# A two-block transformer kernel: weight splits, modulation sums and normalisation passes rearranged between layers

## The chip, the cores and the metric

The kernel runs on one core of one Trainium2 chip. The metric is the device time of one execution in microseconds (us), the median of several runs. A profile is one execution with the hardware profiler on; its span runs from the first instruction to the last. Engines are named as the profile does: PE (TensorE matrix products), PEld (its weight loads), DVE (VectorE), ACT (ScalarE), POOL (GpSimd), SP (SyncE, which issues the large loads).

## The reference

The input is 256 tokens of 1024 values in float32. The first block has four layers. Each projects the tokens, runs causal attention with 16 heads (latent attention in layers 1 and 4, a sliding window in layer 2, forget gates in layer 3), gates the result, projects it back and normalises:

```python
for i in range(DEPTH):                      # 4 layers
    y = branch_i(x)                         # in-projection, attention, gate, out-projection
    x = _layernorm(DEEPNORM_ALPHA * x + y, ln_g[i], ln_b[i])
```

The second block modulates by a vector that depends on `c` alone, mixes the tokens by pooling and attention, and ends in a product-key expert layer:

```python
mod = silu(c) @ w_ada + b_ada               # 6 rows of 1024
shift1, scale1, gate1, shift2, scale2, gate2 = split(mod, 6)
h = rmsnorm(x, norm_mix_g) * (1 + scale1) + shift1
x = x + gate1 * (merged(h) @ w_out)         # pooling and attention branches, merged by gates
h2 = rmsnorm(x, norm_ffn_g) * (1 + scale2) + shift2
x = x + gate2 * peer_ffn(h2)                # 16384 experts, all computed as two dense products
return rmsnorm(x, norm_final_g)
```

## The kernel before, in words

**Products in three parts.** Every float32 weight and activation is split into a high part and a rest, both in the matrix format fp32r, and each product is made of three matmuls (high by high, rest by high, high by rest; `parts_product`, L703 to L707). Weights come as one stream of pieces of 128x1024 (two tiles of depth by 512 columns). SP loads a piece into one of four places of `raw`; ACT copies it to `w_hi` (`split_piece`, L1198); DVE subtracts to get `w_lo` (`split_rest`, L1509, called by `split_next` and `split_ahead`), and raises the counter `piece_lo`. PE waits for that counter before each piece (`take_piece`); SP waits for it before it reloads the place in `raw`. `w_hi` and `w_lo` are rings of four places, which PE frees with `piece_used`.

**A layer's end.** The out-projection makes 256 tokens by 1024 columns, as three units: `out[0]`, the left 512 columns of both token blocks of 128; `out[1]`, the right half of block 0; `out[2]`, the right half of block 1 (`project_closing`). The last two use the same four pieces, so pieces are only freed in `out[2]`. DVE adds each unit to the residual (L1572), takes moments (`bn_stats` L1698 and L1746, `bn_aggr` L1699), ACT takes the root of the variance (`deviation`, L1290), DVE inverts it (`inverse_root`, L1687) and makes the two passes of the layer norm in halves of 512 columns (L1717, L1719). PE turns the normalised block (transposes, L782) into PSUM, and ACT and DVE split it into `xT_hi` (L1246) and `xT_lo` (L1543), the operands of the next layer.

**A layer's start.** `open_layer` turns block 0, then runs `ada_rows` (L821: three float32 matmuls of a 128-column matrix of ones by 512 columns, which sum a third of a modulation row over partitions), then `project_opening`: the first four pieces against block 0, with block 1's turns put before the fourth, and then the same four pieces against block 1. So the fourth product waits for the second pass over block 1 and for the fourth split.

I call the five places where one projection gives way to a normalisation and the next projection **seams**: A, B and C after layers 1 to 3, D after layer 4 (where a modulation follows the layer norm, `modulate_block`, L1731 and L1733), and E after the second block's out-projection (modulation alone).

**The order on each engine is written out by hand.** On DVE, `close_layer` runs: `out[0]`, moments, block 0 of `out[1]` with moments (`take_block`), norm of block 0, one split, `out[2]` with moments (`take_block`), in seam D the modulation of block 0 and the norm of block 1, then the rests of block 0's turns, two more splits, norm of block 1 (in D its modulation), one split, the rests of block 1's turns. ACT's splits run four pieces ahead of use. POOL gates the attention heads, and after that waits for ACT's copies of the three modulation sums (L1246 with a 1x512 destination), stores them (L656), loads the next layer's norm weights once `ln_used` is raised, and prepares the next layer's sums and masks. POOL's own elementwise work is in L580, L586 (gating), L599 to L605 (rotary embedding) and L631 (masks).

Of the kernel before, what the change touches and what calls it, by code (L numbers as in the profile page):

```python
# [14 lines left out]
F32 = mybir.dt.float32  # L15
# [7 lines left out]
P = 128  # L23
# [155 lines left out]
def build(nc, x_in, stream, table_in, bands_in, ln_in, mla_norm_in, sinks_in, wf_in, bf_in, c_in, bada_in, g2_in,  # L179
          pool_w_in, pool_scale_in, aug_in, keys_in, x_spill, mod_rows, out):  # L180
    n_chunks = stream.shape[0]
    with ExitStack() as ctx:
# [81 lines left out]

        moba = dict(mod=cut(0, 6, D), h=cut(6144, B, D), u=cut(8192, B, AW), q=cut(9216, B, AW), k=cut(10240, B, AW),
# [26 lines left out]

        x_end, gate2, final_gain, y_end = cut(2048, B, D), cut(4096, D), cut(5120, D), cut(6144, B, D)
# [50 lines left out]
        def ada_units():  # L344

            return [Unit(plan, "own", [t[0:1] for t in ada_sum[0:2]], [("act", "copy")] * 2, pair=2),
                    Unit(plan, "own", [ada_sum[2][0:1]], [("act", "copy")], pair=3)]
# [107 lines left out]
        hot_ready, g_full, g_taken = sem("hot_ready"), sem("g_full"), sem("g_taken")  # L455
        rms_ready, half_ready, root_ready, gained = sem("rms_ready"), sem("half_ready"), sem("root_ready"), sem("gained")
# [99 lines left out]
        def _(pool):  # L556
# [59 lines left out]
            for l in range(DEPTH):  # L616
# [31 lines left out]
                if l == DEPTH - 1:  # L648
                    load(moba["mod"][:, 0:3].rearrange("p a n -> p (a n)"), rows(mod_rows[0, 0:3 * D]), mod_loaded)
                    load(gain, rows(g2_in[0]), g2_loaded)  # L650
                    load(moba["pw"], pool_w_in, moba_loaded)
                    load(moba["ps"], pool_scale_in, moba_loaded)
                for i in range(ADA_UNITS):
                    n = ADA_UNITS * l + i
                    wait_put(pool, [layers[l]["ada"][i // 2]])
                    pool.dma_start(mod_rows[:, n * COLS:(n + 1) * COLS], ada_sum[i][0:1]).then_inc(mod_stored, 16)  # L656
# [18 lines left out]

            pool.wait_ge(x_ready, 1)
# [9 lines left out]
        def _(pe):  # L686
# [497 lines left out]
        def _(act):  # L1184
# [32 lines left out]
            def evacuate_only(unit):  # L1217
                for part, (engine, how) in enumerate(unit.how):
# [12 lines left out]
                    if how == "pool_scale":  # L1231
                        act.wait_ge(moba_loaded, 48)
                        for t in range(2):
                            ins = act.activation(xT_hi[:, dst[0] + t], bank_of(unit, part)[:, t * S:(t + 1) * S], ACT.Copy,
                                                 scale=moba["ps"][:, dst[0] + t:dst[0] + t + 1])
                        ins.then_inc(evac_act, 1)
                        continue
                    n = int(np.prod(dst.shape[1:]))
# [53 lines left out]
            def mean_square(b):  # L1292

                link(act.activation(moba["h"][:, b], x_tok[:, b], ACT.Square, accum_out=small[:, 8 + b:9 + b]))
                act.activation(small[:, 40 + b:41 + b], small[:, 8 + b:9 + b], ACT.Sqrt, bias=small[:, 5:6],
                               scale=1.0 / D).then_inc(dev_ready, 1)
# [11 lines left out]
            for L in layers:  # L1308
# [61 lines left out]
                deviation(l, 0)  # L1370
                for n in range(1, RING):
                    pieces_behind(L["out"], n)
                if l == DEPTH - 1:
                    act.wait_ge(x_half, 4 * l + 2)
                    mean_square(0)
                    deviation(l, 1)
                    pieces_behind(L["out"], RING)
                    for u in L["next"][0:2]:
                        evacuate_only(u)
                    act.wait_ge(x_half, 4 * l + 4)  # L1380
                    mean_square(1)
                else:
                    for u in L["next"][0:2]:
                        evacuate_only(u)
                    deviation(l, 1)
                    pieces_behind(L["out"], RING)
                for u in L["ada"]:
                    evacuate_only(u)
                for u in L["next"][2:4]:
# [12 lines left out]
            root_table()  # L1402
            wait_put(act, M["out"][1:2])
            mean_square(0)
            for n in range(1, RING):
# [4 lines left out]
            mean_square(1)  # L1410
# [78 lines left out]
        def _(dve):  # L1489
# [22 lines left out]
            def split_next():  # L1512

                dve.wait_ge(piece_hi, done[0] + 1)
# [178 lines left out]
            def take_block(l, b):  # L1693

                u = layers[l]["out"][1 + b]
                evacuate_only(u)
                wait_put(dve, [u])
# [3 lines left out]
            def pair_of_operations(first, second, signal):  # L1701
# [9 lines left out]
            def norm_block(l, b):  # L1711

                inverse_root(small[:, b:b + 1], small[:, 2 + b:3 + b])
# [4 lines left out]
                                                       op0=ALU.subtract, op1=ALU.mult),  # L1718
                    lambda c: dve.scalar_tensor_tensor(out=x[:, c], in0=x[:, c], scalar=small[:, 2 + b:3 + b], in1=ln_gb[:, 1, c],  # L1719
# [6 lines left out]
            def modulate_block(h, scale, shift, b):  # L1726

                inverse_root(small[:, 40 + b:41 + b], small[:, 42 + b:43 + b])
                x = x_tok[:, b]
                pair_of_operations(  # L1730
                    lambda c: dve.scalar_tensor_tensor(out=h[:, b, c], in0=x[:, c], scalar=small[:, 42 + b:43 + b], in1=scale[:, c],  # L1731
                                                       op0=ALU.mult, op1=ALU.mult),
                    lambda c: dve.tensor_tensor(h[:, b, c], h[:, b, c], shift[:, c], ALU.add), h_half)  # L1733

            def close_layer(l):
# [16 lines left out]
                take_block(l, 0)  # L1752
                norm_block(l, 0)
                pieces_behind(out, 1)
                take_block(l, 1)
                if l == DEPTH - 1:
                    dve.wait_ge(x_half, 4 * l + 2)
                    modulate_block(moba["h"], moba["mod"][:, 1], moba["mod"][:, 0], 0)
                    norm_block(l, 1)
                for u in turned[0:2]:  # L1760
                    evacuate_only(u)
                pieces_behind(out, 3)
                if l == DEPTH - 1:
                    dve.wait_ge(x_half, 4 * l + 4)
# [3 lines left out]
                else:  # L1768
                    norm_block(l, 1)
                    dve.wait_ge(x_half, 4 * l + 4)  # L1770
# [143 lines left out]
            out = M["out"]  # L1914
            split_ahead(out[0].pieces_done - 1)
            evacuate_only(out[0])
            split_ahead(out[0].pieces_done)
            dve.wait_ge(g2_loaded, 32)
            dve.wait_ge(mod_loaded, 32)
            gain_scale(moba["mod"][:, 4])  # L1920
            evacuate_only(out[1])
            wait_put(dve, out[0:2])
            modulate_block(peer["h"], moba["mod"][:, 4], moba["mod"][:, 3], 0)
# [5 lines left out]
            modulate_block(peer["h"], moba["mod"][:, 4], moba["mod"][:, 3], 1)  # L1929
# [294 lines left out]
```

## Time and profile before

| What | Value |
|---|---|
| median of 3 runs | 1639.48 us (1636.59 to 1642.1) |
| the profiled execution, its own time | 1634.95 us |
| its span | 1633.2 us |
| PE busy | 1551.2 us (95% of the span) |
| DVE busy | 1132.4 us (69%) |
| ACT busy | 812.6 us (50%) |
| POOL busy | 105.8 us (6%) |
| mean granted clock of PE | 0.986 of full speed |

A row of a timeline gives the start in us, the length in us, the engine, the line, the operation, what it writes and reads, and how many equal instructions were merged (x2). Square brackets hold the idle time before it and what ended that. Lengths of consecutive instructions overlap a little, so two in a row take less than twice the length of one.

### The profile page before, as it was taken

To read this page: it belongs to the slowest core of one execution; us is meant where nothing else is said; L and a number is where in the kernel's file an instruction comes from. 1 tells how busy PE (TensorE), PEld (TensorE's weight loads), DVE (VectorE), ACT (ScalarE), POOL (GpSimd) and SP (SyncE) were. 2 spreads that over 40 slices of the span, in tenths; PEclk is the share of its full clock that TensorE was granted. 3 is DMA by queue.
4 is the path that set the end of the run, shared out by engine and by line. 5 is a ranking of instruction groups with operands and counts; after the bars stand their busy time and mean duration, and the time that the engine had idled before them with its cause. 6 is when DMAs were issued, how large, how long until landed. Compare 5 with 4: busy or idle time off the path is not lost.

```text
span 1633.2 us, 30962 instructions
## 1 busy us (share of the span) xinstructions
PE 1551.2 (95%) x10657; PEld 1339.6 (82%) x10658; DVE 1132.4 (69%) x2580; ACT 812.6 (50%) x1362; POOL 105.8 (6%) x132
## 2 busy tenths in 40 slices
PE   6999999999999989997999999999999999999997
PEld 5867877896777768766999999999998777778886
DVE  3656555656666485447569996888888999965555
ACT  3665454456547545444356765443344444445554
POOL 1120600100013100000000000000000000000000
PEclk9999999999999999989999999999999999999999
DMA  6543653656355556424534556444444544465552
GB/s 239 170 159 118 225 172 131 216 190 228 129 189 189 199 176 233 150 75 155 187 134 170 180 167 206 159 162 155 154 157 151 167 161 160 167 206 193 193 193 103
DMA packets 78214, 280.40 MB, mean 172 GB/s; under 512 B 9376, under 2 KB 11456, under 8 KB 76864
## 3 DMA queue, kind: packets, MB, share of 16 engines
q1 hardware_dynamic: 74176, 261.97, 48.0%
q0 software_dynamic: 3968, 17.52, 3.0%
q8 instruction: 41, 0.67, 0.2%
q14 instruction: 29, 0.24, 0.0%
HBM read 277.31 MB, written 2.14 MB: 171 GB/s over the span
## 4 chain that ended last, share of the span: by engine, by line
PE 81%; DVE 13%; ACT 3%; issue 2%; DMA 0%; POOL 0%; ACTq 0%; DVEq 0%; POOLq 0%
PE banks L705 23%; PE banks L706 22%; PE banks L707 22%; DVE w_lo L1509 5%; PE banks L1122 3%; PE banks L890 2%; PE banks L849 2%; PE banks L788 1%; PE banks L810 1%; PE banks L900 1%; PE banks L899 1%; DVE arena L1993 1%; PE banks L898 1%; ACT w_hi L1198 1%; DVE arena L1989 1%
## 5 line engine op out<-in xcount | busy, mean ns | idle before, releaser
L1509 DVE TENSOR_TENSOR w_lo<-raw,w_hi 128x1024 fp32r<-128x1024 f32 x456 | 549.1, 1208 | 313.6 <-ACT w_hi L1198 309.3
L1198 ACT ACTIVATE w_hi<-raw 128x1024 fp32r<-128x1024 f32 x456 | 474.1, 1043 | 574.3 <-PE banks L707 557.9
L705 PE MATMUL banks<-w_hi,xT_hi 128*128 128x512 f32 (+2 forms) x1140 | 452.8, 397 | 20.4 <-DVE w_lo L1509 10.2
L707 PE MATMUL banks<-w_hi,xT_lo 128*128 128x512 f32 (+2 forms) x1140 | 442.4, 388 | 0.0
L706 PE MATMUL banks<-w_lo,xT_hi 128*128 128x512 f32 (+2 forms) x1140 | 442.0, 388 | 0.0
L705 PE MATMUL banks<-xT_hi,w_hi 128*128 128x256 f32 x1360 | 391.7, 288 | 4.4 <-DVE w_lo L1509 1.7
L706 PE MATMUL banks<-xT_lo,w_hi 128*128 128x256 f32 x1360 | 385.8, 284 | 0.0
L707 PE MATMUL banks<-xT_hi,w_lo 128*128 128x256 f32 x1360 | 385.5, 283 | 0.0
L705 PEld LDWEIGHTS banks<-w_hi,xT_hi 128*128 128x128 f32 x1140 | 216.6, 190 | 67.1 <-ACT xT_hi L1246 8.3
L705 PEld LDWEIGHTS banks<-xT_hi,w_hi 128*128 128x128 f32 x1360 | 261.5, 192 | 5.8 <-issue 3.8
L706 PEld LDWEIGHTS banks<-xT_lo,w_hi 128*128 128x128 f32 x1360 | 262.0, 193 | 0.1
L707 PEld LDWEIGHTS banks<-xT_hi,w_lo 128*128 128x128 f32 x1360 | 261.6, 192 | 0.0
L707 PEld LDWEIGHTS banks<-w_hi,xT_lo 128*128 128x128 f32 x1140 | 216.2, 190 | 45.0
L706 PEld LDWEIGHTS banks<-w_lo,xT_hi 128*128 128x128 f32 x1140 | 217.0, 190 | 40.4 <-issue 0.2
L2055 DVE TENSOR_TENSOR scratch<-scratch 128x256 bf16<-128x256 bf16 x384 | 88.3, 286 | 0.0
L1246 ACT ACTIVATE arena<-banks 128x512 f32<-128x512 f32 (+3 forms) x80 | 45.0, 584 | 59.6 <-PE banks L707 38.5
L1122 PEld LDWEIGHTS banks<-scratch 128*128 128x128 bf16 x1536 | 53.7, 98 | 20.8 <-issue 16.7
L1122 PE MATMUL banks<-scratch 128*128 128x64 bf16 x1536 | 69.2, 194 | 1.1 <-DVE scratch L2055 1.1
L2062 DVE TENSOR_TENSOR arena<-arena,banks 128x256 f32 (+1 forms) x128 | 53.6, 419 | 23.3 <-PE banks L1122 22.9
L1266 ACT ACTIVATE scratch<-scratch,neg_max 128x128 f32<-128x128 f32 (+1 forms) x144 | 63.5, 444 | 1.5 <-DVE neg_max L1626 1.5
L1279 ACT ACTIVATE scratch<-banks 128x384 f32<-128x384 f32 x72 | 35.1, 488 | 52.1 <-PE banks L890 51.9
L890 PEld LDWEIGHTS banks<-kept,scratch 128*128 128x128 f32 x216 | 22.9, 142 | 43.3 <-ACT scratch L1266 26.3
(204 smaller groups left out, 1347.5 us busy)
## 6 DMA issues: line engine op xcount, KB each, us to landing
raw<-stream SPq DMA_DIRECT2D x490, 512.0 KB, 3.5
arena<-ln_in POOLq DMA_DIRECT2D x4, 1024.0 KB, 5.0
arena<-x_spill POOLq DMA_DIRECT2D x3, 1024.0 KB, 9.9
arena<-mod_rows POOLq DMA_DIRECT2D x2, 1536.0 KB, 9.1
raw<-stream SPq DMA_DIRECT2D x6, 256.0 KB, 3.8
arena<-g_in POOLq DMA_DIRECT2D x3, 512.0 KB, 10.4
raw<-stream SPq DMA_DIRECT2D x8, 160.0 KB, 2.4
arena<-bands_in POOLq DMA_DIRECT2D x1, 1024.0 KB, 6.9
```

The source lines that it names most:

```text
L705: pe.matmul(out, stationary[0], moving[0], start=first, stop=False, **k)
L706: pe.matmul(out, stationary[0], moving[1], start=False, stop=False, **k)
L707: return pe.matmul(out, stationary[1], moving[0], start=False, stop=last, **k)
L890: mm = pe.transpose(banks[:, 6 + g % 2, c * P:(c + 1) * P], probs[:, g % 2, c * P:(c + 1) * P], ident)
L1122: mm = pe.matmul(banks[:, 4 + s % 2, t * HALF:(t + 1) * HALF], hot2[:, s % 2, t // 2, :, t % 2], hot1[:, s % 2, part, t // 2, :, t % 2], s ...
L1198: act.activation(part(w_hi[:, s]), part(half_raw(s)), ACT.Copy).then_inc(piece_hi, 1)
L1246: act.activation(dst, src, fn).then_inc(evac_act, 1)
L1266: ins = act.activation(probs[:, g % 2, lo:hi], s_sb[:, g % 2, lo:hi], ACT.Exp, scale=-1.0, bias=neg_max[:, g % 4, b:b + 1], accum_out=row_ ...
L1279: act.activation(probsT[:, g % 2], banks[:, 6 + g % 2, 0:384], ACT.Copy).then_inc(probsT_ready, 1)
L1509: dve.tensor_tensor(part(w_lo[:, s]), part(half_raw(s)), part(w_hi[:, s].bitcast(F32)), ALU.subtract).then_inc(piece_lo, 1)
L2055: ins = dve.tensor_tensor(hot1[:, s % 2, part], match1, picks[2 + part].broadcast_to(mine), ALU.mult)
L2062: dve.tensor_tensor(mine, mine, banks[:, 4 + s % 2, 0:GT * HALF].rearrange("p (t n) -> p n t", t=GT), ALU.mult).then_inc(g_taken, 1)
```

## The change

Four things change. (1) Of the next layer's first four weight pieces, POOL makes the `w_lo` of the last three in seams A to C and of all four in seam D, in turn with DVE through `piece_lo`. (2) `ada_rows` uses 32 columns of ones instead of 128 and puts its three products in different column groups of PE, so each sum lands on another group of partitions; ACT copies it from there and POOL stores it from there. (3) DVE takes `out[2]` and the rests of block 0's turns before the moments of block 1, and in seam D before its norm. ACT's order in the seams follows. (4) Each pair of passes is reordered so that the first pass doesn't need the root: in the layer norm the inverse is taken between the passes; in the modulation the first pass multiplies by the scale, the second multiplies by the root and adds the shift. The mean square is taken in halves of 512 columns. In seam E, POOL makes one of the four first passes, `gain_scale` moves ahead of `out[0]`, and two first passes run before `out[1]`.

```diff
+        by_pool = [[L["out"][-1].pieces_done + n for n in range(0 if L is layers[-1] else 1, RING)] for L in layers]
...
@@ POOL, after gate_heads(l) and, in layer 4, four loads
+                for n in by_pool[l]:
+                    pool.wait_ge(piece_hi, n + 1)
+                    pool.wait_ge(piece_lo, n)
+                    pool.tensor_tensor(w_lo[:, n % RING], half_raw(n % RING), w_hi[:, n % RING].bitcast(F32),
+                                       ALU.subtract).then_inc(piece_lo, 1)
...
+            pool.wait_ge(scale_ready, 1)
+            wait_put(pool, M["out"][2:3])
+            pool.tensor_tensor(peer["h"][:, 1, COLS:D], x_tok[:, 1, COLS:D], moba["mod"][:, 4, COLS:D], ALU.mult).then_inc(h_scaled, 1)
             pool.wait_ge(x_ready, 1)
             pool.dma_start(x_spill, x_tok).then_inc(spilled, 16)
@@ PE, ada_rows
-                    mm = pe.matmul(banks[:, 4 + i], const("ones")[:, 0:P], ada_sum[i], start=True, stop=True)
+                    mm = pe.matmul(banks[32 * i:32 * (i + 1), 4 + i], const("ones")[:, 0:32], ada_sum[i], start=True, stop=True,
+                                   tile_position=(0, 32 * i))
@@ ACT
-            def mean_square(b):
-                link(act.activation(moba["h"][:, b], x_tok[:, b], ACT.Square, accum_out=small[:, 8 + b:9 + b]))
...
+            def square_half(b, half):
+                c = slice(half * COLS, (half + 1) * COLS)
+                link(act.activation(squares[:, b, c], x_tok[:, b, c], ACT.Square, accum_out=small[:, 48 + 2 * b + half:49 + 2 * b + half]))
...
                 root_table()
-                deviation(l, 0)
-                for n in range(1, RING):
-                    pieces_behind(L["out"], n)
                 if l == DEPTH - 1:
...
+                    pieces_behind(L["out"], 1)
+                    deviation(l, 0)
+                    pieces_behind(L["out"], 2)
+                    square_normed(0)
                 else:
...
+                    deviation(l, 0)
+                pieces_behind(L["out"], RING - 1)
+                for u in L["next"][0:2]:
+                    evacuate_only(u)
+                pieces_behind(L["out"], RING)
+                deviation(l, 1)
                 for u in L["ada"]:
                     evacuate_only(u)
+                if l == DEPTH - 1:
+                    square_normed(1)
@@ DVE, split_next
+                if any(done[0] in pieces for pieces in by_pool):
+                    done[0] += 1
+                    return
+                if any(done[0] - 1 in pieces for pieces in by_pool):
+                    dve.wait_ge(piece_lo, done[0])
@@ DVE, pair_of_operations, norm_block, modulate_block
                 for half in range(2):
                     note(first(slice(half * COLS, (half + 1) * COLS)))
                     placed.append(order[0])
+                inverse_root(*root)
                 for half in range(2):
...
-                    lambda c: dve.scalar_tensor_tensor(out=h[:, b, c], in0=x[:, c], scalar=small[:, 42 + b:43 + b], in1=scale[:, c],
-                                                       op0=ALU.mult, op1=ALU.mult),
-                    lambda c: dve.tensor_tensor(h[:, b, c], h[:, b, c], shift[:, c], ALU.add), h_half)
+                    lambda c: dve.tensor_tensor(h[:, b, c], x[:, c], scale[:, c], ALU.mult),
+                    (small[:, 40 + b:41 + b], small[:, 42 + b:43 + b]),
+                    lambda c: dve.scalar_tensor_tensor(out=h[:, b, c], in0=h[:, b, c], scalar=small[:, 42 + b:43 + b], in1=shift[:, c],
+                                                       op0=ALU.mult, op1=ALU.add), h_half)
@@ DVE, close_layer
-                take_block(l, 0)
+                evacuate_only(out[1])
+                moments(l, 0)
                 norm_block(l, 0)
                 pieces_behind(out, 1)
-                take_block(l, 1)
                 if l == DEPTH - 1:
                     dve.wait_ge(x_half, 4 * l + 2)
                     modulate_block(moba["h"], moba["mod"][:, 1], moba["mod"][:, 0], 0)
-                    norm_block(l, 1)
+                evacuate_only(out[2])
                 for u in turned[0:2]:
                     evacuate_only(u)
-                pieces_behind(out, 3)
+                moments(l, 1)
+                norm_block(l, 1)
+                dve.wait_ge(x_half, 4 * l + 4)
                 if l == DEPTH - 1:
...
                     modulate_block(moba["h"], moba["mod"][:, 1], moba["mod"][:, 0], 1)
...
```

## Rows read from the trace of the kernel before

**Rows 1.** Waits of PE: who it waited for; us in total, times, longest us.

```profile
PE banks L705 <- DVE w_lo L1509: 11.9, 7, 5.1
PE banks L782 <- DVE arena L1733: 9.3, 2, 4.8
```

**Rows 2.** Timeline of PE in seam A (start, length, [idle before <- what ended it]).

```profile
156.98 1.03 PE L782 MATMUL banks<-kept,arena 128*128 128x128 f32 x8
157.85 2.74 PE L821 MATMUL banks<-arena 128*128 128x512 f32 x6
160.29 0.53 PE L705 MATMUL banks<-w_hi,xT_hi 128*128 128x512 f32 x1
...
165.14 1.32 PE L782 MATMUL banks<-kept,arena 128*128 128x128 f32 x8 [0.29 <-DVE arena L1719]
167.18 0.50 PE L705 MATMUL banks<-w_hi,xT_hi 128*128 128x512 f32 x1 [0.72 <-DVE w_lo L1509]
```

**Rows 3.** Timeline of DVE in seam A.

```profile
153.83 0.16 DVE L1687 RECIPROCAL small<-small 128x1 f32<-128x1 f32 x1 [0.36 <-ACT small L1290]
...
156.68 1.22 DVE L1509 TENSOR_TENSOR w_lo<-raw,w_hi 128x1024 fp32r<-128x1024 f32 x1
...
159.39 1.24 DVE L1543 TENSOR_TENSOR xT_lo<-banks,xT_hi 128x512 fp32r<-128x512 f32 x2
160.55 2.35 DVE L1509 TENSOR_TENSOR w_lo<-raw,w_hi 128x1024 fp32r<-128x1024 f32 x2
...
164.34 1.41 DVE L1719 SCALAR_TENSOR_TENSOR arena<-arena,small 128x512 f32<-128x512 f32 x2
165.90 1.23 DVE L1509 TENSOR_TENSOR w_lo<-raw,w_hi 128x1024 fp32r<-128x1024 f32 x1
```

**Rows 4.** The chain that ended last, layer 1's attention: four products in column groups.

```profile
106.71 0.99 PE banks L810 x8
```

**Rows 5.** Groups of POOL's instructions by form (count, busy us, mean ns).

```profile
L586 POOL TENSOR_TENSOR arena<-arena 128x512 f32<-128x512 f32 x9 | 11.4, 1271 | 118.0 <-DVE arena L1640 118.0
...
L580 POOL TENSOR_TENSOR arena<-arena 128x128 f32<-128x128 f32 x4 | 1.7, 456 | 5.0 <-DVE arena L1640 5.0
```

**Rows 6.** Timelines of POOL and then DVE in layer 1's rotary embedding.

```profile
79.63 0.73 POOL L601 TENSOR_TENSOR arena<-arena 128x256 f32<-128x256 f32 x1
80.33 1.73 POOL L602 TENSOR_TENSOR arena<-arena 128x256 f32<-128x256 f32 x1
...
79.90 1.55 DVE L1509 TENSOR_TENSOR w_lo<-raw,w_hi 128x1024 fp32r<-128x1024 f32 x1 [0.88 <-ACT w_hi L1198]
```

**Rows 7.** Timeline of POOL in seam A: its stores of the modulation sums.

```profile
162.27 1.51 POOL L656 DMA_DIRECT2D mod_rows<-arena  x3 [28.09 <-ACT arena L1246]
```

**Rows 8.** Timelines of DVE and PE in seam D.

```profile
581.73 0.16 DVE L1687 RECIPROCAL small<-small 128x1 f32<-128x1 f32 x1 [0.36 <-ACT small L1290]
...
589.51 1.97 PE L782 MATMUL banks<-kept,arena 128*128 128x128 f32 x8 [4.82 <-DVE arena L1733]
591.27 4.52 PE L821 MATMUL banks<-arena 128*128 128x512 f32 x6
...
600.62 0.50 PE L705 MATMUL banks<-w_hi,xT_hi 128*128 128x512 f32 x1
```

**Rows 9.** Stretches of 2 us in seam D (busy us by engine, granted clock, DMA share, GB/s).

```profile
588.00:590.00 2.00, 0.49 (x3) 0.49 (x4) 2.00 (x5) 0.65 (x1) 0.00 (x0) 0.51 0.20 80
...
594.00:596.00 2.00, 2.00 (x6) 0.96 (x5) 2.00 (x3) 1.46 (x5) 0.00 (x0) 0.79 0.00 0
```

**Rows 10.** Timelines of ACT and PE in seam E.

```profile
770.94 1.06 ACT L1294 ACTIVATE arena<-arena 128x1024 f32<-128x1024 f32 x1
...
774.72 1.97 PE L782 MATMUL banks<-kept,arena 128*128 128x128 f32 x8 [4.43 <-DVE arena L1733]
```

**Rows 11.** Timeline of PE before the second block's out-projection.

```profile
743.29 1.97 PE L788 MATMUL banks<-kept,arena 128*128 128x128 f32 x16 [3.09 <-DVEq L1911]
```

More of the change, by code:

```diff
@@ L291, in build @@
         g_rest = scratch[:, 1152:1408]
+        squares = cut(8192, B, D)
         x_end, gate2, final_gain, y_end = cut(2048, B, D), cut(4096, D), cut(5120, D), cut(6144, B, D)
@@ L344, in ada_units @@
         def ada_units():
-            return [Unit(plan, "own", [t[0:1] for t in ada_sum[0:2]], [("act", "copy")] * 2, pair=2),
-                    Unit(plan, "own", [ada_sum[2][0:1]], [("act", "copy")], pair=3)]
+            return [Unit(plan, "own", [row_of(0), row_of(1)], [("act", "row")] * 2, pair=2),
+                    Unit(plan, "own", [row_of(2)], [("act", "row")], pair=3)]
         layers = []
@@ L1237, in evacuate_only @@
                         continue
+                    if how == "row":
+                        i = 2 * (unit.pair - PAIRS) + part
+                        act.activation(dst, bank_of(unit, part)[32 * i:32 * i + 1], ACT.Copy).then_inc(evac_act, 1)
+                        continue
                     n = int(np.prod(dst.shape[1:]))
@@ L1402, in _ @@
             root_table()
+            wait_put(act, M["out"][0:1])
+            for b in range(B):
+                square_half(b, 0)
+            pieces_behind(M["out"], 1)
             wait_put(act, M["out"][1:2])
-            mean_square(0)
-            for n in range(1, RING):
+            square_half(0, 1)
+            for n in range(2, RING):
                 pieces_behind(M["out"], n)
@@ L1691, in pieces_behind, with moments, pair_of_operations @@
                 split_ahead(closing[-1].pieces_done - RING + n)
[L1693 to L1697, printed above, removed]
+            def moments(l, b):
+                wait_put(dve, layers[l]["out"][1 + b:2 + b])
                 link(dve.bn_stats(stats[:, b, 1], x_tok[:, b, COLS:D]))
                 dve.bn_aggr(mean_var[:, b], stats[:, b].rearrange("p a n -> p (a n)")).then_inc(var_ready, 1)
-            def pair_of_operations(first, second, signal):
+                dve.wait_ge(var_ready, B * l + b + 1)
+            def pair_of_operations(first, root, second, signal):
                 placed = []
@@ L1917, in _, with scaled, rooted @@
             split_ahead(out[0].pieces_done)
-            dve.wait_ge(g2_loaded, 32)
-            dve.wait_ge(mod_loaded, 32)
-            gain_scale(moba["mod"][:, 4])
+            wait_put(dve, out[0:1])
+            left, right = slice(0, COLS), slice(COLS, D)
+            def scaled(b, c):
+                note(dve.tensor_tensor(peer["h"][:, b, c], x_tok[:, b, c], moba["mod"][:, 4, c], ALU.mult))
+            def rooted(b):
+                settle()
+                inverse_root(small[:, 40 + b:41 + b], small[:, 42 + b:43 + b])
+                if b:
+                    dve.wait_ge(h_scaled, 1)
+                for c in (left, right):
+                    dve.scalar_tensor_tensor(out=peer["h"][:, b, c], in0=peer["h"][:, b, c], scalar=small[:, 42 + b:43 + b],
+                                             in1=moba["mod"][:, 3, c], op0=ALU.mult, op1=ALU.add).then_inc(h_half, 1)
+            for b in range(B):
+                scaled(b, left)
             evacuate_only(out[1])
-            wait_put(dve, out[0:2])
-            modulate_block(peer["h"], moba["mod"][:, 4], moba["mod"][:, 3], 0)
+            wait_put(dve, out[1:2])
+            scaled(0, right)
+            rooted(0)
             evacuate_only(out[2])
```

44 lines of the change are left out of this document (21 added, 23 removed).

## The prediction

> **What bounds the kernel now.** I read the waits of PE first, because PE sets the end: its largest waits inside the work are for VectorE's `w_lo` and for the modulation's last pass [rows 1], and the second of these occurs only in seams D and E. Then I read seam A on PE [rows 2]. Little is lost there: block 0's turns follow the closing products at once, the modulation sums take 157.85 to 160.3, three products run, then PE stands 0.29 us before block 1's turns and 0.72 us before the fourth product, which starts at 167.18. That instant is the mark of seams A, B and C (B and C repeat the pattern). VectorE shows why [rows 3]: from 153.5 it is never idle, and its order (norm of block 0, a split, moments, rests, two splits, norm of block 1, a split) ends in exactly the two things PE waits for. In D PE stands 4.82 us and its fourth product starts at 600.62 [rows 8]; in E it stands 4.43 us [rows 10]. So the path through a seam is VectorE's serial work, and the change takes work off it. The question is what GpSimd costs in exchange.
>
> **The price of a split on GpSimd.** No row shows one. Its multiply of 512 columns takes 1271 ns, of 128 columns 456 ns [rows 5]: 2.12 ns a column, so 1024 columns take 2.36 us, against 1.22 on VectorE [rows 3]. From above, two of 512 columns give 2.54. I take 2.36, since the two forms are of the same operation.
>
> **The two engines hold each other up.** This decides the sum. GpSimd's 256-column operation at 79.63 takes 0.73; the next, issued at 80.33 while VectorE subtracts two SBUF operands, takes 1.73 [rows 6]. VectorE's split at 79.90, begun while GpSimd's was under way, takes 1.55 instead of 1.23 [rows 3, 6]: it could begin only at 80.22, which is 0.59 into GpSimd's 0.73. So whoever has two SBUF operands in hand keeps the other out until 0.14 before its end, and the one that waits comes next. A split on GpSimd would then hold off VectorE for 2.36 - 0.14 = 2.22 us. VectorE's instructions with an operand in PSUM (residual, rests) or with one operand (moments) are not concerned; the passes of norm and modulation have two SBUF operands and are. The Trainium skill (SBUF — State Buffer, section Who interferes with whom) states this as a port pair that is locked for the whole instruction; the trace agrees but for those 0.14. By the page's rule the hold would be 2.36 and the sum below 0.3 higher in each seam, by the rows it is 2.22, and I take the rows.
>
> **Seams A, B, C, worked in A's times.** VectorE's aggregate ends at 153.47, and the wait for the root, 0.36 [rows 3], is covered by the first pass. Two passes of 0.66 each half, the inverse (0.2) and two second passes end at 156.45 instead of 156.7; the split that VectorE keeps ends at 157.6. PE's turns don't come earlier: the closing products end at 157.1. The sums in column groups should cost what four such products cost, 0.99 [rows 4], instead of 2.44 [rows 2]; bounds are that and no saving. They end at 158.9. VectorE takes `out[2]` (0.65) and both rests (1.24 [rows 3]) to 159.5, so the first product starts at 159.0, 1.3 us earlier than 160.29 [rows 2]. That gain is not kept: PE catches up with the splits and with block 1. GpSimd's first split runs 157.7 to 160.06, its second begins at 160.13 and holds to 162.35. VectorE has the moments of block 1 (0.9) at 160.4 and wants its first pass: it waits to 162.35. The first half goes to 163.0; GpSimd's third split, asked for at 162.56, has waited and holds to 165.2; the second half goes to 165.85, the inverse to 166.05, the second passes to 166.7 and 167.4. Before, they ended at 165.75 [rows 3]. Block 1's turns end 0.7 behind that, as in rows 2, and the fourth product starts at 168.1 instead of 167.18: **+0.9 us** each, **+2.7** for three. If VectorE's two halves went ahead of GpSimd's third split it would be +0.7; with 2.54 a split, +1.3; if sums save nothing, the same, as that time is covered by the stand behind it. From below, if nothing is held up: VectorE's passes end at 163.4, GpSimd's third split (157.7 + 3 x 2.43) at 165.0, the fourth product starts there, -2.2 each.
>
> **Queues.** GpSimd is idle for 28.09 us until its stores [rows 7], so the splits start when their operands are there. Behind them wait the three stores (ready at 162.27, now 165.4), the next norm weights, the cleared sums and the masks: some 3 us later, for use in the next attention and the next seam, and nothing on the path waits for them. SP reloads a place in `raw` when the split is done: the four end at 157.6, 160.1, 162.5 and 165.3, where VectorE's ended at 157.9, 161.7, 162.9 and 167.1 [rows 3], so no load is later. Of ACT's work only the order changes, and its fourth copy ends at 159.8, well ahead of GpSimd's third split.
>
> **Seam D.** Here GpSimd makes all four. VectorE's first passes run 581.4 to 582.8 (its aggregate ends at 581.37 [rows 8]). The first split starts when ACT has copied the piece, about 582.2, and holds 582.6 to 584.85; the first second pass goes to 585.5, the second split holds to 587.6, the other half goes to 588.3, where the old kernel was done by 584.6. ACT's half square, by half of the 1.06 [rows 10] and a fixed part about 0.6, its sum and the root take 1.2: 589.5. The third and fourth copies are queued behind them on ACT, so the modulation's first passes are free. Its second passes end at 590.7 and 591.3, and PE turns block 0 at 590.7, 1.2 us later than 589.51 [rows 8]. The sums, 3.96 from 591.27 to 595.23 on the lowered clock, shrink to some 1.5, so the first product is 1 us earlier. The fourth split holds 594.25 to 596.5 and with it the norm of block 1, which is ready at 594.9. Four norm passes (to 599.4), the square, the root and the modulation follow, 602.05; the turns and the fourth product come at 603.3 against 600.62: **+2.7**. From above, with the halves in the other order in front of the modulation, +4.4; from below, with nothing held up, -3.3.
>
> **Seam E.** GpSimd makes one multiply of 1.27 [rows 5], from 770.5 to 771.8, beside the rests, which read PSUM. `out[2]` is no longer behind a modulation (0.5 us earlier), ACT squares half instead of 1024 columns in 1.06 [rows 10] (0.45), and the first pass is done before the root (0.66): turns start at 773.1 instead of 774.72 [rows 10], **-1.6**; from above 0 if GpSimd is late, from below -4 if the clock doesn't fall there.
>
> **Sum.** 2.7 + 2.7 - 1.6 = **+3.8 us**. The profiled execution took 1634.95 us, so the changed one should take 1638.8; it lay 4.5 below the median of the runs, 1639.48, so I forecast **1643.3 us**, with 1639 to 1648 as this case's own range. A measurement of this kernel can tell about 0.3%, 4.9 us, from no change: this counts as no change.
>
> **Rivals.** *Nothing is held up* (or only for moments): VectorE's three splits in each of seams A to C simply disappear from its path. 3 x -2.2 - 3.3 - 1.6 = -11.5 us, **1628 us**. For it: the waits that rows 1 name are all on this path, and rows 6 show holds of small operations only. Against it: all the holds that rows 6 show fit one price. *The clock falls in the new stands* (slower): in A to C PE would stand 0.8 us before the third product and 2.85 us before block 1's turns. After 4.82 us in D PE ran at a granted 0.51, half speed (1.2 of 2.4 GHz), and was back at full speed only within 594 to 596 [rows 9]: from 0.79 there, at 594.8, 5.3 us after its restart [rows 8], which cost 2.6 us. After 3.09 us it had not fallen: the 16 transposes took 1.97 [rows 11], no slower than eight in 1.03 [rows 2]. So it decides between 3.1 and 4.4 us of standing, and the forecast's stand lies just below; half a microsecond more, from a longer split, brings it there. Three falls add 8.0: 3.8 + 8.0 = +11.8, **1651 us**. *The splits aren't taken by GpSimd in time*: its idle time [rows 7] excludes that, and I give it nothing.
>
> **Chances.** The forecast has 0.38 and is within 0.3%. Nothing held up has 0.34 and is faster by over 0.3%: one pair of holds is thin ground for a price that is three times as long. The clock has 0.28 and is slower by over 0.3%. Cases of both signs hold most of the chance, so the range takes both: from 1628 less 3 for E's lower bound, 1625, to 1651 and one for the longer split, 1652.
>
> **What would show it.** Passes at the old L1717 and L1719 of block 1 that take 2 us and more instead of 0.7, next to GpSimd's `w_lo` rows of 2.4 to 2.8, show the hold; passes at 0.7 beside them refute it. The sums' group should take 1 us in A to C. PE should wait for block 1's second pass some 3 us in A, B and C, with a granted clock of 1.0 there if the forecast holds and 0.5 if the second rival does. In D its first stand should grow by 1.2 us, in E shrink by 1.6. The forecast is wrong if the fourth product starts earlier, measured from the closing products, than 10 us after them (167.18 against 157.1).

## The result, and the profile after

The changed kernel is slower: median 1647.53 us (12 runs, 1641.57 to 1655.57) against 1641.26 (12 runs, 1636.59 to 1646.13) for the kernel before on the same chip, a ratio of 1.0041 with a 95% interval of 1.0026 to 1.0057, or +6.7 us by the ratio. A second comparison (e11_after_again below) gave 1.0070 (1.0040 to 1.0099). The forecast was +3.8 us; the range held the time. The profiled execution has a span of 1646.1 us.

To compare seams without what varies between executions, I use three marks. In A to C it is the time from the start of block 0's turns to the start of the fourth product (in A, 156.98 to 167.18 = 10.20 us before [rows 2]). In D it runs from the start of VectorE's aggregate for block 0 to the fourth product, in E from block 0's turns to the next block's first product.

PE's waits in the changed kernel (us in total, times, longest); [rows 1] is their counterpart:

```profile
PE banks L797 <- DVE arena L1769: 9.3, 2, 6.2
PE banks L797 <- DVE arena L1756: 7.4, 3, 2.5
PE banks L797 <- DVE arena L1971: 3.0, 1, 3.0
PE banks L720 <- POOL w_lo L663: 1.9, 3, 0.7
```

The second and the last are new: 2.5 us in each of A, B and C for the second pass of block 1's norm, and a short wait for GpSimd's splits. E's stand fell from 4.43 [rows 10] to 3.0. VectorE and then GpSimd in seam A (start, length), as in [rows 3]:

```profile
157.93 1.29 DVE L1580 TENSOR_TENSOR xT_lo<-banks,xT_hi 128x512 fp32r<-128x512 f32 x2
159.13 0.68 DVE L1733 BATCH_NORM_STATS2 stats<-arena 128x6 f32<-128x512 f32 x1
...
160.09 2.73 DVE L1753 SCALAR_TENSOR_TENSOR arena<-arena,mean_var 128x512 f32<-128x512 f32 x1
162.74 2.86 DVE L1753 SCALAR_TENSOR_TENSOR arena<-arena,mean_var 128x512 f32<-128x512 f32 x1
...
165.71 0.75 DVE L1756 SCALAR_TENSOR_TENSOR arena<-arena,small 128x512 f32<-128x512 f32 x1
...
157.36 2.39 POOL L663 TENSOR_TENSOR w_lo<-raw,w_hi 128x1024 fp32r<-128x1024 f32 x1 [23.58 <-DVE w_lo L1541]
159.89 2.38 POOL L663 TENSOR_TENSOR w_lo<-raw,w_hi 128x1024 fp32r<-128x1024 f32 x1
162.41 2.64 POOL L663 TENSOR_TENSOR w_lo<-raw,w_hi 128x1024 fp32r<-128x1024 f32 x1
```

This is the hold: while GpSimd's instruction runs, VectorE's pass with two SBUF operands does not. The first pass is issued 0.20 us behind GpSimd's second split and takes 2.73 us, the next 2.86, where both together took 1.41. Subtract the 0.75 of an undisturbed pass (165.71): the first could begin at 162.07, 0.20 before GpSimd's end at 162.27, the second at 164.85, 0.20 before 165.05. GpSimd's third split has waited behind the first pass and lasts 2.64. The rests and the moments beside GpSimd's first split are as short as ever. PE in seams A, D and E:

```profile
156.59 1.03 PE L797 MATMUL banks<-kept,arena 128*128 128x128 f32 x8
157.56 1.06 PE L836 MATMUL banks<-arena 128*32 128x512 f32 x6
158.87 0.47 PE L720 MATMUL banks<-w_hi,xT_hi 128*128 128x512 f32 x1 [0.26 <-DVE xT_lo L1580]
...
166.51 1.71 PE L797 MATMUL banks<-kept,arena 128*128 128x128 f32 x8 [2.49 <-DVE arena L1756]
167.88 0.78 PE L720 MATMUL banks<-w_hi,xT_hi 128*128 128x512 f32 x1
...
603.58 1.97 PE L797 MATMUL banks<-kept,arena 128*128 128x128 f32 x8 [6.23 <-DVE arena L1769]
...
614.87 1.97 PE L797 MATMUL banks<-kept,arena 128*128 128x128 f32 x8 [3.02 <-DVE arena L1769]
616.49 0.78 PE L720 MATMUL banks<-w_hi,xT_hi 128*128 128x512 f32 x1
...
788.47 1.96 PE L797 MATMUL banks<-kept,arena 128*128 128x128 f32 x8 [3.00 <-DVE arena L1971]
792.07 0.55 PE L720 MATMUL banks<-xT_hi,w_hi 128*128 128x256 f32 x1 [1.64 <-DVE xT_lo L1580]
```

The sums take 1.06 instead of 2.74, and the first product starts sooner behind the turns; the stand of 2.49 takes all of it back. The turns behind that stand last 1.71 instead of 1.32 and the fourth product 0.78 instead of 0.50: PE's clock has fallen. Stretches of 2 us in seam A (busy us by engine, granted clock, DMA share, GB/s):

```profile
164.00:166.00 2.00, 0.02 (x1) 0.00 (x0) 1.97 (x3) 0.00 (x0) 2.00 (x3) 1.00 0.43 166
166.00:168.00 2.00, 1.48 (x9) 1.25 (x9) 1.22 (x3) 0.60 (x1) 1.03 (x3) 0.82 0.82 265
168.00:170.00 2.00, 2.00 (x7) 1.61 (x6) 1.29 (x2) 0.60 (x1) 0.84 (x3) 0.50 0.63 197
170.00:172.00 2.00, 2.00 (x8) 1.58 (x8) 0.00 (x0) 0.00 (x0) 1.71 (x4) 0.82 0.82 329
```

What is missing from 1.00 in the last three, 2 x (0.18 + 0.50 + 0.18) = 1.7 us of full clock, is lost while PE is busy. B and C look the same, and so does D behind its new second stand.

### The profile page after: what moved, and what is told of

Its sections match the earlier page's. It is cut to its first block, busy times and chain, and to the rows that moved or that the text cites. A ratio compares the mean times of both kernels' runs of the same rounds, so it can differ in the third digit from the quotient of the medians.

```text
span 1646.1 us, 31003 instructions
## 1 busy us (share of the span) xinstructions
PE 1554.3 (94%) x10658; PEld 1341.4 (81%) x10658; DVE 1136.5 (69%) x2566; ACT 815.6 (50%) x1374; POOL 138.9 (8%) x146
## 4 chain that ended last, share of the span: by engine, by line
PE 79%; DVE 13%; ACT 3%; issue 3%; DMA 2%; POOL 0%; ACTq 0%; DVEq 0%; POOLq 0%
PE banks L720 22%; PE banks L722 21%; PE banks L721 21%; DVE w_lo L1541 4%; PE banks L1138 3%; PE banks L906 2%; PE banks L865 2%; PE banks L803 1%; PE banks L825 1%; PE banks L916 1%; PE banks L915 1%; DMA arena<-x_spill 1%; ACT w_hi L1214 1%; DVE arena L2049 1%; PE banks L797 1%
## 5 line engine op out<-in xcount | busy, mean ns | idle before, releaser
L1541 DVE TENSOR_TENSOR w_lo<-raw,w_hi 128x1024 fp32r<-128x1024 f32 (+2 forms) x443 | 533.8, 1209 | 318.2 <-ACT w_hi L1214 314.7
L1266 ACT ACTIVATE arena<-banks 128x512 f32<-128x512 f32 (+1 forms) x68 | 38.8, 586 | 58.6 <-PE banks L722 38.0
```

The source lines that it names most:

```text
L1266: act.activation(dst, src, fn).then_inc(evac_act, 1)
L1541: dve.tensor_tensor(part(w_lo[:, s]), part(half_raw(s)), part(w_hi[:, s].bitcast(F32)), ALU.subtract).then_inc(piece_lo, 1)
```

## The experiments

All were timed in turn with the kernel before on the same chip: e1 to e4 on one, e5 to e7 on one, e8 and e9 on one, e10 and e11 on one. So ratios of runs on different chips are compared only through the kernel before. The marks are read from one profiled execution of each run. "Unread matmuls" are products of data at hand into a free bank that nobody reads: they keep PE busy in a stand and change no result.

| Run | ratio (95% interval) | A, B, C | D | E |
|---|---|---|---|---|
| before | 1 | 10.20, 10.19, 10.18 | 19.46 | 9.18 |
| after | 1.0041 (1.0026 to 1.0057) | 11.29, 11.33, 11.19 | 22.67 | 7.63 |
| e1_vector_splits | 1.0005 (0.9991 to 1.0019) | 10.14, 10.14, 10.26 | 20.19 | 7.33 |
| e2_splits_only | 1.0077 (1.0053 to 1.0100) | 11.48, 11.11, 11.11 | 24.21 | 9.18 |
| e3_fill | 1.0017 (1.0000 to 1.0034) | 10.99, 11.00, 11.20 | 21.52 | 7.19 |
| e4_chunks | 1.0059 (1.0039 to 1.0079) | 12.64, 11.49, 12.09 | 21.06 | 7.50 |
| e5_one_of_four | 0.9952 (0.9933 to 0.9970) | 9.00, 9.00, 9.00 | 18.81 | 7.57 |
| e6_one_and_fill | 0.9945 (0.9928 to 0.9962) | 9.00, 9.00, 9.00 | 18.81 | 7.12 |
| e7_before_fill | 0.9976 (0.9959 to 0.9992) | 10.19, 10.19, 10.19 | 19.47 | 8.67 |
| e8_one_and_more_fill | 0.9957 (0.9936 to 0.9978) | 9.01, 9.01, 9.01 | 18.81 | 7.13 |
| e9_before_one | 0.9987 (0.9960 to 1.0014) | 9.06, 9.06, 9.05 | 19.69 | 9.18 |
| e10_fill_a_to_c | 1.0021 (1.0001 to 1.0041) | 11.00, 10.99, 11.21 | 22.66 | 7.65 |
| e11_after_again | 1.0070 (1.0040 to 1.0099) | 10.99, 11.33, 11.19 | 22.66 | 7.39 |

**e1_vector_splits**: the changed kernel with all splits back on VectorE.

```diff
-        by_pool = [[L["out"][-1].pieces_done + n for n in range(0 if L is layers[-1] else 1, RING)] for L in layers]
+        by_pool = [[] for L in layers]
@@ close_layer, behind the rests of block 0
+                pieces_behind(out, 3)
                 moments(l, 1)
```

> The changed kernel, but VectorE makes all the splits again: one after block 0's norm, two between the rests of block 0's turns and the moments of block 1, the fourth after block 1's norm; everything else as changed. If GpSimd's splits cost the time because they hold VectorE's passes: two passes in seams A to C take 1.4 us again instead of 5.5, the fourth product of seam A comes 1.5 us earlier than in the changed kernel (at 166.4 in its times), PE stands too briefly for the clock to fall, and D loses its holds too: 3 x (1.5 + 1.7 for the fall) + some 4 = 13 us less than the changed kernel, 5 to 7 us below the kernel before. If the cost lies in the other parts (new order, root between the passes, sums in column groups, seam E): about as slow as the changed kernel, 6 us above the kernel before.

VectorE's first passes of block 1 in its seam A:

```profile
162.54 1.41 DVE L1753 SCALAR_TENSOR_TENSOR arena<-arena,mean_var 128x512 f32<-128x512 f32 x2
```

The passes are back to 1.41 a pair and the marks of A to C to those of before, so the whole loss there hangs on GpSimd's splits. The gain over before did not come. With four splits on VectorE its chain through a seam is as long as it was, and the shorter sums, the new order and the pass ahead of the root gain nothing in A to C; D is 0.73 worse, E 1.85 better.

**e2_splits_only**: the kernel before with the `by_pool` lists, GpSimd's splits and the two conditions in `split_next` alone (their diff is that of the change).

> The kernel before with one part of the change alone: GpSimd makes three of the four splits in seams A to C and all four in D; order, roots, sums and seam E are those of before. If the hold is the cost: passes of block 1 of 5 us for two in A to C, a fall of the clock there, and 6 to 14 us above the kernel before, as seam E's gain is missing. If GpSimd's help is a gain that other parts spoil: 5 us or more below the kernel before.

VectorE in its seam A, with GpSimd beside it:

```profile
162.93 5.57 DVE L1729 SCALAR_TENSOR_TENSOR arena<-arena,mean_var 128x512 f32<-128x512 f32 x2
...
160.26 7.68 POOL L658 TENSOR_TENSOR w_lo<-raw,w_hi 128x1024 fp32r<-128x1024 f32 x3 [23.91 <-DVE w_lo L1516]
```

The splits on GpSimd alone make the kernel slower, by 0.77%. Beside them the rest of the change is worth something, but by the marks only in D and E (24.21 against 22.67, 9.18 against 7.63).

**e4_chunks**: each GpSimd split as four instructions of 256 columns.

```diff
-                    pool.tensor_tensor(w_lo[:, n % RING], half_raw(n % RING), w_hi[:, n % RING].bitcast(F32),
-                                       ALU.subtract).then_inc(piece_lo, 1)
+                    for c in range(0, PIECE, PIECE // 4):
+                        cut4 = slice(c, c + PIECE // 4)
+                        ins = pool.tensor_tensor(w_lo[:, n % RING, cut4], half_raw(n % RING)[:, cut4],
+                                                 w_hi[:, n % RING, cut4].bitcast(F32), ALU.subtract)
+                    ins.then_inc(piece_lo, 1)
```

> The changed kernel with each of GpSimd's splits cut into four instructions of 256 columns. If an instruction of GpSimd holds the shared operands as a whole and the waiting engine comes next: a half pass of VectorE waits 0.6 us at most instead of 2.2, so the first two half passes of block 1 end after some 2.7 us instead of 5.5, block 1's turns begin 2 us earlier in seams A to C, and the fourth product then waits for GpSimd's last split, which comes later than before the cut (some 167.5 to 168.2 in the times of the changed kernel's seam A). The stand is cut in two shorter ones, so the clock may not fall: 0 to 7 us less than the changed kernel. If the hold is by amount of data, not by instruction: passes as long as in the changed kernel.

Timelines of seam A: VectorE, GpSimd, PE.

```profile
160.10 1.90 DVE L1756 SCALAR_TENSOR_TENSOR arena<-arena,mean_var 128x512 f32<-128x512 f32 x2
...
162.11 2.15 DVE L1759 SCALAR_TENSOR_TENSOR arena<-arena,small 128x512 f32<-128x512 f32 x2
...
157.36 10.42 POOL L665 TENSOR_TENSOR w_lo<-raw,w_hi 128x256 fp32r<-128x256 f32 x12 [23.57 <-DVE w_lo L1544]
...
164.99 0.77 PE L723 MATMUL banks<-w_hi,xT_hi 128*128 128x512 f32 x1 [3.11 <-POOL w_lo L665]
```

Now VectorE gets in between any two of GpSimd's instructions and loses little (1.90 and 2.15 a pair). GpSimd pays instead, 10.42 for the three where uncut ones took 157.36 to 165.05 = 7.69, and PE waits 3.11 us for it. Some 1.1 of the 2.7 us more is the cutting itself, as twelve instructions of 256 columns at 0.73 [rows 6] come to 8.8. So the hold lasts one instruction, whoever waits comes next, and cutting the work finer only moves the loss to the other engine.

**e5_one_of_four**: GpSimd makes only the second split of each seam, at a place where VectorE reads PSUM or one operand.

```diff
-        by_pool = [[L["out"][-1].pieces_done + n for n in range(0 if L is layers[-1] else 1, RING)] for L in layers]
+        by_pool = [[L["out"][-1].pieces_done + 1] for L in layers]
@@ POOL
                 for n in by_pool[l]:
+                    if l == DEPTH - 1:
+                        pool.wait_ge(h_half, 2)
                     pool.wait_ge(piece_hi, n + 1)
@@ close_layer
                 moments(l, 1)
+                pieces_behind(out, 3)
                 norm_block(l, 1)
```

> The changed kernel with GpSimd making one split of each seam only, the second piece, at a time when VectorE reads PSUM or one operand: in A to C right behind VectorE's own first split, in D once block 0's modulation is done. VectorE makes the third piece after block 1's moments and the fourth after block 1's norm. Hold theory: GpSimd's split takes 2.4 us, all but finished before VectorE's next instruction with two SBUF operands, so passes stay at 0.7 each, and VectorE is spared one split of 1.2 us per seam: against the run with all splits on VectorE (fourth product 10.14 us after block 0's turns) the fourth product comes 1.2 to 1.5 us earlier in A to C (8.7 to 9.0 us after the turns), D's second stand shrinks from 3.42 to some 2.2, and the whole takes 4 to 6 us less than that run, 0.2% to 0.4% below the kernel before. A theory in which GpSimd slows VectorE whatever VectorE reads: residual, rests and moments of 1.3 to 2 us instead of 0.7, and no gain over the kernel before.

VectorE, GpSimd and PE in seam A:

```profile
157.72 0.68 DVE L1611 SCALAR_TENSOR_TENSOR arena<-arena,banks 128x512 f32<-128x512 f32 x1
158.54 1.29 DVE L1582 TENSOR_TENSOR xT_lo<-banks,xT_hi 128x512 fp32r<-128x512 f32 x2
159.75 0.68 DVE L1735 BATCH_NORM_STATS2 stats<-arena 128x6 f32<-128x512 f32 x1
...
161.85 1.41 DVE L1755 SCALAR_TENSOR_TENSOR arena<-arena,mean_var 128x512 f32<-128x512 f32 x2
...
157.98 2.39 POOL L665 TENSOR_TENSOR w_lo<-raw,w_hi 128x1024 fp32r<-128x1024 f32 x1 [23.57 <-DVE w_lo L1543]
...
164.17 1.32 PE L799 MATMUL banks<-kept,arena 128*128 128x128 f32 x8 [0.32 <-DVE arena L1758]
166.21 0.50 PE L722 MATMUL banks<-w_hi,xT_hi 128*128 128x512 f32 x1 [0.72 <-DVE w_lo L1543]
```

The residual, the rests and the moments run beside GpSimd's 2.39 us at their usual 0.68, 1.29 and 0.68, and the mark is 9.00 in all three seams, 1.20 less than before. The Trainium skill (SBUF — State Buffer, section Who interferes with whom) says that a VectorE instruction with at most one SBUF input doesn't contend with GpSimd, outside VectorE's 2-port modes; these rows agree. One expectation missed: D's second stand is 3.53, not 2.2, because its turns and sums for block 0 ran at full clock there (1.06 us for the sums, 1.93 in e1) and it came to the stand sooner. The fourth product there is 1.38 earlier than in e1_vector_splits all the same. By the marks, 3 x 1.19 + 0.65 + 1.61 = 5.8 us less than before, or 0.36%; measured 0.48%, with 0.30% to 0.67%. **This version beats both kernels.**

**e9_before_one**: the kernel before, with only the second split of A to C on GpSimd (the rest of the edit is that of e2).

```diff
+        by_pool = [[L["out"][-1].pieces_done + 1] if L is not layers[-1] else [] for L in layers]
```

> The kernel before, with its order, sums and passes, and only the second split of seams A to C made by GpSimd, beside VectorE's residual, moments and rests. If the gain of the one-of-four run comes from that split alone: passes of 0.7 each, the fourth product 1.0 to 1.2 us earlier in A to C (9.0 to 9.2 us after block 0's turns instead of 10.20), and 3 to 4 us (0.2%) less than the kernel before. If it needs the new order (moments behind the rests) or the shorter sums: the fourth product no more than 0.4 earlier, because PE's sums of 2.44 us or a held pass take the place, and a total within 0.1% of the kernel before.

The mark is 9.06 in all three, 1.14 earlier: by the marks, the gain in A to C needs neither the new order nor the shorter sums. Over three seams that is 3.4 us, 0.2%; the interval of the total holds both that and zero, so the total doesn't show it.

**e3_fill, e10_fill_a_to_c, e11_after_again**: the changed kernel with unread matmuls in its stands (e10 only those of A to C), and the changed kernel itself as partner of e10. The edit of e10, in parts:

```diff
+            def fill(count):
+                for _ in range(count):
+                    pe.matmul(banks[:, 7], const("zeros").bitcast(BF16)[:, 0:P], kept[:, 0:2 * P].bitcast(BF16), start=True, stop=True)
@@ open_layer
-                project_opening(unit, turned, lambda: turn_block(1))
+                def other():
+                    fill(0 if unit is M["u"][0] else 10)
+                    turn_block(1)
+                project_opening(unit, turned, other)
```

> The changed kernel with matrix products that nobody reads put into PE's stands (into a bank of PSUM that is free there): 10 of 512 columns before block 1's turns in seams A to D, 26 before block 0's turns in D, 12 and 6 in E; each should take 0.21 us. It leaves every wait where it is and only keeps PE busy in it. If the falls of the clock are a cost by themselves: the granted clock stays at 1.0 in A to C, where it was 0.5 for 3.4 us (1.7 us lost each), and in D and E: 3 x 1.7 + D 1.7 and 2 to 3 + E 2 = some 10 us less than the changed kernel, about 4 us below the kernel before. If the clock's fall is only a sign of the stand: within 2 us of the changed kernel.

> The changed kernel with 10 unread matmuls before block 1's turns in A, B and C, and none in D and E: it prices the three falls of the clock that the changed kernel shows there, beside the same kernel without them, timed in turn with it. Each fall is 3.4 us at half clock. If PE is the bound in that stretch, it loses 1.7 us in each, 5.1 in all: this kernel 0.3% below the changed one. If other engines cover most of it: less than 0.15% below.

> The changed kernel itself, as the partner of the one filled in A to C on the same chip. By the first comparison 0.26% to 0.57% above the kernel before.

Seam A of e10_fill_a_to_c, stretches of 2 us:

```profile
166.00:168.00 2.00, 1.86 (x12) 1.50 (x13) 1.21 (x3) 1.11 (x2) 0.68 (x2) 1.00 0.64 231
168.00:170.00 2.00, 2.00 (x10) 1.67 (x9) 0.89 (x2) 0.09 (x1) 1.21 (x3) 1.00 0.86 283
170.00:172.00 2.00, 2.00 (x10) 1.65 (x10) 0.54 (x1) 1.46 (x2) 1.42 (x4) 1.00 0.67 252
```

The passes are held as in the changed kernel (the marks stay 0.8 to 1.0 above those of the kernel before), but the clock stays at 1.00, and the kernel is 0.49 points nearer to the kernel before than its partner. Three falls of 1.7 us are 5.1 us, 0.31 points; the two intervals allow that and more. Against the first comparison's 1.0041 it would be 0.20 points. The totals alone don't size it well; the traces do. These are PE's rows behind its products of seam A, in the kernel before, the changed kernel and e10:

```profile
209.05 0.93 PE L834 MATMUL banks<-arena 64*128 64x128 f32 x8 [0.83 <-ACT arena L1243]
...
211.00 0.93 PE L850 MATMUL banks<-arena 64*128 64x128 f32 x8 [0.83 <-ACT arena L1263]
...
209.03 0.93 PE L850 MATMUL banks<-arena 64*128 64x128 f32 x8 [0.83 <-ACT arena L1275]
```

From block 0's turns (156.98, 156.59 and 156.21) that is 52.07, 54.41 and 52.82 us. So some 50 us on, the changed kernel is 2.34 behind, and 0.75 behind where the clock was kept up: 1.6 us of seam A's loss is the clock's, and no wait of PE up to there makes it good. So in this seam the fall costs more than the hold that brings the stand.

**e6_one_and_fill, e8_one_and_more_fill, e7_before_fill**: unread matmuls in D and E of e5's kernel (10, 8, 12 and 6; in e8 14 instead of 8) and of the kernel before (20, 18 and 6).

> The kernel with one split of four on GpSimd, and in addition unread matmuls in PE's stands of seams D (10 before block 0's turns, 8 before block 1's) and E (12 before block 1's turns, 6 before the first product). If the clock costs what the filled run of the changed kernel showed (about 4 us for all five seams, some 2 of it in D and E): eight turns of 1.0 instead of 1.6 to 2.0 us and sums of 1.06 instead of 1.93 in D, no granted clock under 0.9 in D and E, and 2 to 5 us less than the same kernel unfilled: 0.4% to 0.7% below the kernel before. If clock falls in D and E lay beside VectorE's work anyway: no difference from the unfilled one.

> The kernel with one split of four on GpSimd, with 14 unread matmuls before block 1's turns in D where the run before it had 8 (which left 1.77 and 0.81 us of standing behind them and a first product at half clock), the other unread matmuls as there. If that fall costs what falls at A to C cost (about 1.7 us): the product behind D's second stand takes 0.5 instead of 0.80 us, and the whole 0.5 to 2 us less than with 8, that is 0.55% to 0.7% below the kernel before. If standing by itself is what costs, and the clock little: no difference, 0.5% to 0.55% below.

> The kernel before with unread matmuls in its stands of D (20 before block 0's turns) and E (18 before block 1's turns, 6 before the first product), nothing else changed. My price of a fall, 2.6 us, for two falls: 3 to 5 us below the kernel before (0.2% to 0.3%), with turns of 1.0 instead of 1.97 and sums of 2.7 instead of 4.52 in D. If the lowered clock is covered by VectorE's work behind it (block 1's norm ends the seam in D): turns as short, but the fourth product no earlier, and less than 1.5 us of gain.

In D the fill gains nothing at the fourth product: 18.81 with and without, 19.47 against 19.46. There the turns and the sums do run at full clock, as PE's timeline of e7_before_fill in D shows beside [rows 8], but VectorE's chain to block 1 ends the seam:

```profile
591.12 1.26 PE L782 MATMUL banks<-kept,arena 128*128 128x128 f32 x8 [0.49 <-DVE arena L1745]
592.21 2.74 PE L821 MATMUL banks<-arena 128*128 128x512 f32 x6
```

In E the mark falls by 0.5, and behind it the clock is kept up too: 1.00 from 776 to 784 in e7, where the kernel before has 0.50 from 774 to 782. The rows of PE at its next wait behind E, before and in e7, show what that is worth:

```profile
827.27 7.38 PE L1098 MATMUL banks<-arena 128*128 128x128 f32 x64 [0.83 <-ACT arena L1246]
...
827.09 7.38 PE L1110 MATMUL banks<-arena 128*128 128x128 f32 x64 [0.83 <-ACT arena L1258]
```

From block 0's turns (769.03 and 771.28) that is 58.24 and 55.81, so 2.4 us less in E. e7 is 0.24% below before; whether e6 and e8 are better than e5 can't be told from these intervals.

## Why the prediction was half right

**The hold** was right in mechanism and in size. A GpSimd split was priced at 2.36 us and takes 2.39 undisturbed (2.51 in the mean of 13, waits included); the hold was put to end 0.14 before it, and ended 0.20 before. The passes of block 1 were forecast to start at 162.35, the third split to hold to 165.2; the trace has 162.07 and 164.85. Its whole seam lies 0.39 earlier (block 0's turns at 156.59 instead of 156.98), so within the seam they came 0.1 us later than forecast at most. The price of A to C, +0.9 each and +2.7 in all, is met by e10, where no fall of the clock adds to it: 0.80 + 0.80 + 1.03 = 2.63.

**The sums** were to take 0.99 and took 1.06, and that gain was not kept, as forecast. **Queues**: GpSimd's stores came at 165.0 (forecast 165.4), and PE's list of waits names no load of weights.

**Seam D** was forecast at +2.7 and is +3.21 by its mark. Its first turns come 603.58 - 593.82 = 9.76 behind the aggregate instead of 589.51 - 581.16 = 8.35, so 1.4 later where 1.2 was forecast. Of the 3.21, 0.73 come with the new order even with all splits on VectorE (e1), and 2.5 with GpSimd's. **Seam E**: -1.6 forecast, 9.18 - 7.63 = 1.55 measured. The rows that the D mark starts from, before and after:

```profile
581.16 0.21 DVE L1699 BATCH_NORM_AGGREGATE mean_var<-stats 128x2 f32<-128x12 f32 x1
...
593.82 0.21 DVE L1734 BATCH_NORM_AGGREGATE mean_var<-stats 128x2 f32<-128x12 f32 x1
```

**The step that failed** is the bound of the second rival: "it decides between 3.1 and 4.4 us of standing", so that the forecast's stand of 2.85 (0.8 ahead of it) would leave the clock alone. The stands came out at 2.5 with 0.6 ahead of them, and the clock fell in A, B and C all the same. The bound took the length of the stand alone as what decides, from few stands on each side, and that is wrong: behind the 3.09 [rows 11] the kernel before keeps a granted clock of 1.00, behind 2.5 the changed kernel falls to 0.50. The trace of the kernel before already held a row against it, which the prediction doesn't name: 1.81 us of standing, behind which eight turns take 1.94 instead of 1.03. And the stand of rows 11 itself, unchanged at 3.09, is followed by half clock (0.50 from 758 to 764) in the changed kernel, where the 16 turns take 2.60:

```profile
260.34 1.94 PE L788 MATMUL banks<-kept,arena 128*128 128x128 f32 x8 [1.81 <-issue]
...
756.62 2.60 PE L803 MATMUL banks<-kept,arena 128*128 128x128 f32 x16 [3.09 <-DVEq L1946]
```

What does decide it, these runs leave open. The price of a fall was also off: 2.6 was read from D's longer stretch of half clock, and in A to C it is 1.7. The main case of +3.8 is what e10 does (its marks give 2.63 + 3.20 - 1.53 = +4.3; measured 0.21%, 3.4 us). The changed kernel adds 5.1 for three falls, of which 0.6 already lie in its marks: 3.24 + 3.21 - 1.55 + 4.5 = 9.4 us, 0.57%, between the two measured 0.41% and 0.70%. So the forecast case and that rival happened together; I had set them against each other.

What the prediction passed over was the better version. It named the instructions of VectorE that are not held up, and in the changed kernel these stand in a row of some 3 us right behind VectorE's first split (157.11 to 160.06 in seam A): room for one split on GpSimd.

## What to carry to other kernels

When GpSimd takes elementwise work off VectorE, lay it beside the instructions of VectorE that read PSUM or have one SBUF operand, and give it no more than fits there: one split of 2.4 us gained 1.2 us by the mark in each of A, B and C, three lost 1.0 to 1.1 (0.8 to 1.0 where the clock was kept up). Price a stand of PE twice, once as time and once as what a fallen clock takes from the busy stretch behind it, and don't draw a safe length from two examples. A stand behind which another engine ends the seam (D) gains nothing from a clock kept up.

## What the runs showed that I had not expected

The same stand does not always bring the fall. In e1_vector_splits, 1.27 us of standing, the turns and 0.71 more were followed by half clock in A and by full clock in B:

```profile
168.00:170.00 2.00, 2.00 (x6) 1.57 (x5) 0.05 (x1) 0.00 (x0) 1.71 (x4) 0.50 1.07 422
...
296.00:298.00 2.00, 2.00 (x10) 1.66 (x9) 0.36 (x1) 0.00 (x0) 1.45 (x3) 1.00 0.86 340
```

In e2_splits_only stands of 2.28, 2.30 and 2.30 us in A, B and C were followed by half clock in A alone. And between the two profiled executions of the changed kernel, with spans of 1646.1 and 1640.3, the marks agree within 0.3 us: that difference lies outside the seams, and the mean granted clock differs with it, 0.980 against 0.984. The nine times of e11 go the same way, from 1642.21 us at 0.984 to 1657.95 at 0.974. A profiled pair alone (1633.2 and 1646.1) would have doubled the cost of this change.
